# A hybrid decoder layer on 8 cores: input RMSNorm interleaved with the K and V projections, weight loads reordered

## Chip, cores and metric

The kernel runs on the 8 cores of one Trainium2 chip, one program for all. Each core computes 2048 tokens of the output and, for the attention window and the pooling, also normalises and projects the 2048 tokens before them (the halo). The cores don't talk to one another; they share the chip's memory. The metric is device microseconds of the slowest core.

## What is computed

One decoder layer: a token mixer (dilated windowed attention beside causal pooling), a cross-attention into 256 memory tokens, and a SwiGLU feed-forward part. The change touches the first part, up to the queries:

```python
def rms_norm(x, g):
    y = x * lax.rsqrt(jnp.mean(x * x, axis=-1, keepdims=True) + EPS)
    return y * g

def parallel_mixer(xn, cos, sin, w_in, q_norm_g, k_norm_g, ...):
    q, k, v, u = split(xn @ w_in)              # 12 query heads, 4 key, 4 value heads of 128; u: 512
    q = rope_partial(rms_norm(q, q_norm_g), cos, sin) * (HEAD_DIM ** -0.5)
    k = rope_partial(rms_norm(k, k_norm_g), cos, sin)   # rotates the first 32 of 128
    ...                                        # attention of q on k, v
    pooled = pool_mixer(u, pool_w, pool_scale) # trailing means over 2, 4, 8, 16 positions minus the token
    return jnp.concatenate([attn, pooled], axis=-1) @ w_out

h = h + parallel_mixer(rms_norm(h, mix_norm_g), cos, sin, ...)
```

## The kernel before

Everything lies transposed: features on the 128 partitions, tokens along the free axis, in blocks of 512 tokens. A core has eight blocks, 0 to 3 of the halo and 4 to 7 of its own. A block of x is 2 MB in float32 (8 chunks `kc` of 128 features).

The order of the work is the order in which the Python code emits it. The class `Prog` keeps one list of instructions for each engine; an instruction waits for the last writers and readers of the keys it names, and each engine takes its list strictly in order. SP's list holds the loads of x, of the positions, and small copies; POOL's list holds its own arithmetic and, between it, the weight loads (`WLOAD`, float32 in memory to bf16 on the core). `P.barrier()` makes every engine wait for all that has been emitted. `DMA` at line 306, `WLOAD` at 309, matmuls at 268, ScalarE (`ACT`) at 279, two-operand arithmetic (`TT`) at 282 on VectorE or POOL, scaled multiplies (`STT`) at 291 on VectorE, copies (`CP`) at 297: these helper lines are the ones that the profile shows.

The stages up to the queries are:

- Start: constants, two x tiles (`xst`, two buffers), the positions in eight small loads, and from these the tables `sin_all` and `cos_all`. Barrier.
- RMSNorm of the eight blocks (`rms_block`). For each chunk ScalarE squares it and TensorE sums it over the partitions with a matmul with ones; then Ln and Exp give the scale and VectorE multiplies the eight chunks (`xn`). Barrier.
- Pooling: weights `w_in_d[0]` and `w_in_d[1]` are loaded, 16 groups of eight matmuls give u, VectorE and POOL add shifted copies, 16 matmuls and copies give `pooled`. Barrier.
- K, then V (`proj_phase`): a unit is one block and one head. `st0` does its eight matmuls, `st1` (one unit later) the head's RMSNorm for K (Square, a sum on TensorE, Ln, Exp, a multiply) or one copy for V, `st2` (two units later) the rotation for K: a matmul with `Rm`, a product with sin on VectorE (`t1`), a product with cos on POOL (`t2`) and the add on POOL. `load_cs` brings a block's cos and sin rows to 32 partitions by four copies `arena<-arena` on SP's queue. All four write the same key, so each waits for the one before; there are two such buffers. Barrier.
- Q: three groups of 16 units, as for K, of the blocks 4 to 7. Barrier, then attention.

Of the kernel before, what the change touches and what calls it, by code (L numbers as in the profile page):

```python
# [16 lines left out]
TOK = 2048  # L17
# [209 lines left out]
def _build_program_inner():  # L227
# [20 lines left out]
    with es:  # L248
# [123 lines left out]
        xst = [view(R_C, 4096, F32), view(R_C + 16 * KB, 4096, F32)]  # L372
# [30 lines left out]
        sqb = [view(R_G + i * KB, 512, BF16) for i in range(2)]  # L403
        sdr = [view(R_G + 2 * KB + i * 2 * KB, 512, F32) for i in range(2)]

        def rms_block(src_kc, dst_kc, gcol0, tagsrc, tagdst, uid, ps_bank=7):
            for kc in range(8):
                s = sqb[kc % 2]
                ACT(s, src_kc(kc), AF.Square, [tagsrc], [("sq", kc % 2)])
                MM(psb[ps_bank][:, :], ones, s, kc == 0, kc == 7, [("sq", kc % 2), "ones"], [("ps", ps_bank)])  # L410
            sd = sdr[uid % 2]
            ACT(sd, psb[ps_bank][:, :], AF.Ln, [("ps", ps_bank), "cols_eps"], [("sdr", uid % 2)], bias=col(C_EPS), scale=1.0 / D)
            ACT(sd, sd, AF.Exp, [("sdr", uid % 2)], [("sdr", uid % 2)], scale=-0.5)
            for kc in range(8):
                STT(dst_kc(kc), src_kc(kc), col(gcol0 + kc), sd, ALU.mult, ALU.mult,
                    [tagsrc, ("sdr", uid % 2), "cols"], [tagdst(kc)])

        for b in range(8):
            xs = xst[b % 2]
            if b >= 2:  # L420
                DMA("sp", xs.rearrange("p (k t) -> p k t", k=8), xT_v[:, :, 512 * b:512 * b + 512], (), [("xst", b % 2)])
            rms_block(lambda kc, xs=xs: xs[:, kc * 512:(kc + 1) * 512],
                      lambda kc, b=b: xn_blk(b, kc), C_MIX, ("xst", b % 2),
                      lambda kc, b=b: ("xn", b, kc), b, ps_bank=6 + b % 2)
# [25 lines left out]
        for ch in range(4):  # L450
            CP("dve", u_nat[:, ch * NU: ch * NU + 16], psb[4][:, ch * 16:(ch + 1) * 16], [("ps", 4)], [("u", ch)])
        for g in range(4):
            ug = u_nat[:, g * NU:(g + 1) * NU]
            cur, ckey = ug, ("u", g)
            vfrom = 0
            bufs = [tmpA, tmpB]
            eng = "pool" if g == 1 else "dve"
            for lvl in range(g + 1):
                s = 1 << lvl
                nxt = bufs[lvl % 2]  # L460
                nkey = ("ptmp", lvl % 2)
                v2 = vfrom + s
                TT(eng, nxt[:, v2:NU], cur[:, v2:NU], cur[:, v2 - s:NU - s], ALU.add, [ckey], [nkey])
                cur, ckey, vfrom = nxt, nkey, v2
            w = float(1 << (g + 1))
            STT(d_bf[:, g * TOK:(g + 1) * TOK], cur[:, 16:NU], 1.0 / w, ug[:, 16:NU], ALU.mult, ALU.subtract,
                [ckey, ("u", g)], [("d", g)])
            t16 = view(R_C + 67 * KB, 16, F32)
            TT("dve", t16, cur[:, 16:32], cnt[:, g * 16:(g + 1) * 16], ALU.mult, [ckey, "cnt"], ["t16"])
            TT("dve", d_bf[:, g * TOK: g * TOK + 16], t16, ug[:, 16:32], ALU.subtract, ["t16", ("u", g)], [("d", g)])  # L470
        for g in range(4):
            for tb in range(4):
                bank = (g * 4 + tb) % 4
                MM(psb[bank][:, :], poolw[:, g * 128:(g + 1) * 128], d_bf[:, g * TOK + tb * 512: g * TOK + tb * 512 + 512],
                   True, True, ["poolw", ("d", g)], [("ps", bank)])
# [13 lines left out]
        def load_cs(b):
            i = cs_state["n"] % 2  # L490
            cs_state["n"] += 1
            Cb, Sb = CSb[i]
            for half in range(2):
                DMA("sp", Cb[16 * half:16 * half + 16, :], cos_all[16 * b:16 * b + 16, :], ["cos_all"], [("cs", i)])
                DMA("sp", Sb[16 * half:16 * half + 16, :], sin_all[16 * b:16 * b + 16, :], ["sin_all"], [("cs", i)])
            return i

        unit_ctr = {"n": 0}

        def proj_phase(wi, blocks, kind, dest_fn, gcol):  # L500
            if wi + 1 <= 5:
                WLOAD(wbuf[(wi + 1) % 2], w_in_d[wi + 1], [("wbuf", (wi + 1) % 2)])
            wb = wbuf[wi % 2]
            units = []
            for b in blocks:
                for h in range(4):
                    units.append((b, h, None))
            cs_of = {}

            def st0(u, n):  # L510
                b, h, _ = u
                if kind == "qk" and h == 0:
                    cs_of[b] = load_cs(b)
                bank = n % 3
                for kc in range(8):
                    MM(psb[bank][:, :], wb[:, kc * 512 + h * 128: kc * 512 + h * 128 + 128], xn_blk(b, kc),
                       kc == 0, kc == 7, [("wbuf", wi % 2), ("xn", b, kc)], [("ps", bank)])

            def st1(u, n):
                b, h, csi = u  # L520
                bank = n % 3
                dest, dkey = dest_fn(b, h)
                if kind == "v":
                    CP("act" if n % 2 == 0 else "dve", dest, psb[bank][:, :], [("ps", bank)], [dkey])
                    return
                s = sqb[n % 2]
                ACT(s, psb[bank][:, :], AF.Square, [("ps", bank)], [("sq", n % 2)])
                sb = 3 + n % 2
                MM(psb[sb][:, :], ones, s, True, True, [("sq", n % 2), "ones"], [("ps", sb)])
# [3 lines left out]
                STT(dest, psb[bank][:, :], col(gcol), sd, ALU.mult, ALU.mult,  # L533
                    [("ps", bank), ("sdr", n % 2), "cols", "cols_qs"], [dkey])

            def st2(u, n):
                if kind == "v":
                    return
                b, h, _ = u
                csi = cs_of[b]  # L540
                dest, dkey = dest_fn(b, h)
# [9 lines left out]
            n = len(units)
            for i in range(n + 2):
                if i < n:
                    st0(units[i], i)
                if 0 <= i - 1 < n:
# [4 lines left out]
        proj_phase(1, range(8), "qk", lambda b, h: (KT[:, h * 4096 + b * 512: h * 4096 + b * 512 + 512], ("KT", h, b)), C_K)  # L560
        proj_phase(2, range(8), "v", lambda b, h: (VT[:, h * 4096 + b * 512: h * 4096 + b * 512 + 512], ("VT", h, b)), None)
# [481 lines left out]
```

How the kernel before makes its waits and increments, by code:

```python
            def run_stream(e, eh):  # L147
                known = {}
                nw = 0
                for o in self.streams[e]:
                    waits = {}
                    for d in o.deps:
                        key = id(d.sem)
                        if known.get(key, 0) >= d.val:
                            continue
                        if key not in waits or waits[key][1] < d.val:
                            waits[key] = (d.sem, d.val)
                    if o.is_dma and o.prev_val > 0:
                        key = id(o.sem)
                        if known.get(key, 0) < o.prev_val:
                            if key not in waits or waits[key][1] < o.prev_val:
                                waits[key] = (o.sem, o.prev_val)
                    for key, (s, v) in waits.items():
                        eh.wait_ge(s, v)
                        known[key] = v
                        nw += 1
                    if o.emit is None:
                        continue
                    ins = o.emit(eh)
                    if o.is_dma:
                        ins.then_inc(o.sem, 16)
                    elif o.needs_inc:
                        ins.then_inc(o.sem, 1)
                if e == "sp":
                    for o in final_wait_ops:
                        if known.get(id(o.sem), 0) < o.val:
                            eh.wait_ge(o.sem, o.val)
                            known[id(o.sem)] = o.val
                stats[e] = (len(self.streams[e]), nw)
```

## Time and profile before

| | |
|---|---|
| median of 3 runs | 1462.02 us (1461.82 to 1463.94) |
| profiled execution, its own time | 1462.12 us |
| its span (slowest core, core 4) | 1460.6 us |
| spans of the 8 cores | 1445.9 to 1460.6 us |
| TensorE busy | 1123.8 us (77%) |
| VectorE, ScalarE, POOL busy | 538.0, 499.9, 291.5 us |

The stages of core 4, in us from the start of the span: start to 45, RMSNorm to 141, pooling to 224, K to 313, V to 373, Q to 520, attention to 737, the output projection to 797, cross-attention to some 970, feed-forward to the end. The share of busy time is a mean over stages that have different limits, so the rows below are read by stretch.

### The profile page before, as it was taken

To read this page: it belongs to the slowest core of one execution; us is meant where nothing else is said; L and a number is where in the kernel's file an instruction comes from. 1 tells how busy PE (TensorE), PEld (TensorE's weight loads), DVE (VectorE), ACT (ScalarE), POOL (GpSimd) and SP (SyncE) were. 2 spreads that over 40 slices of the span, in tenths; PEclk is the share of its full clock that TensorE was granted. 3 is DMA by queue.
4 is the path that set the end of the run, shared out by engine and by line. 5 is a ranking of instruction groups with operands and counts; after the bars stand their busy time and mean duration, and the time that the engine had idled before them with its cause. 6 is when DMAs were issued, how large, how long until landed. Compare 5 with 4: busy or idle time off the path is not lost.

```text
span 1460.6 us, 17934 instructions; the slowest of 8 cores (1445.9 to 1460.6 us)
## 1 busy us (share of the span) xinstructions
PE 1123.8 (77%) x5501; PEld 526.3 (36%) x5584; DVE 538.0 (37%) x831; ACT 499.9 (34%) x891; POOL 291.5 (20%) x284
## 2 busy tenths in 40 slices
PE   0242818989888946766787477789999998999999
PEld 0000303334333345655633122234444443444444
DVE  0444173531344436656733262462212113112111
ACT  0453115741455734554500466732111004111100
POOL 0000015960488843222200000000000000000000
PEclk9999958999999967767989669989999998999999
DMA  5253202010220030000071600033447470535643
GB/s 133 74 156 124 49 0 41 14 34 1 40 40 13 10 59 1 2 1 1 2 230 30 114 1 0 1 58 58 68 78 121 96 152 22 83 64 86 109 107 88
DMA packets 47947, 86.20 MB, mean 59 GB/s; under 512 B 3184, under 2 KB 12656, under 8 KB 47856
## 3 DMA queue, kind: packets, MB, share of 16 engines
q0 software_dynamic: 26560, 47.52, 19.8%
q1 hardware_dynamic: 21296, 37.55, 8.5%
q8 instruction: 48, 0.79, 0.2%
q14 instruction: 43, 0.35, 0.1%
HBM read 121.56 MB, written 8.39 MB: 89 GB/s over the span
## 4 chain that ended last, share of the span: by engine, by line
PE 65%; ACT 11%; DVE 8%; DMA 7%; issue 5%; POOL 3%; ACTq 0%; SPq 0%; DVEq 0%; POOLq 0%
PE ps L268 63%; ACT arena L279 11%; DVE arena L282 4%; POOL arena L282 3%; DVE arena L291 3%; DMA arena<-xT 2%; DMA arena<-pos 2%; PE ps L271 2%; DMA arena<-w_ckv_t 1%; DVE arena L297 1%; DMA arena<-w_in_t 1%; ACTq L164 0%; ACT L279 0%; DVEq L164 0%; DMA arena<-arena 0%
## 5 line engine op out<-in xcount | busy, mean ns | idle before, releaser
L268 PE MATMUL ps<-arena 128*128 128x512 bf16 (+2 forms) x5225 | 1099.6, 365 | 271.2 <-ACT arena L279 156.6
L268 PEld LDWEIGHTS ps<-arena 128*128 128x128 bf16 x5308 | 505.3, 105 | 863.4 <-issue 433.8
L279 ACT ACTIVATE arena<-ps 128x256 bf16<-128x256 f32 (+3 forms) x474 | 240.1, 516 | 471.8 <-PE ps L268 416.2
L282 POOL TENSOR_TENSOR arena<-arena 32x512 f32<-32x512 bf16 (+3 forms) x234 | 257.3, 1111 | 246.7 <-ACT arena L279 153.8
L282 DVE TENSOR_TENSOR arena<-ps,arena 128x512 f32<-128x512 f32 (+2 forms) x256 | 195.8, 780 | 204.2 <-PE ps L268 185.5
L279 ACT ACTIVATE arena<-arena 128x512 f32<-128x512 f32 (+4 forms) x279 | 174.8, 652 | 242.6 <-PE ps L268 89.9
L282 DVE TENSOR_TENSOR arena<-arena,ps 128x512 bf16<-128x512 f32 x88 | 60.5, 688 | 235.8 <-PE ps L268 233.0
L291 DVE SCALAR_TENSOR_TENSOR arena<-arena 128x512 bf16<-128x512 f32 (+3 forms) x142 | 100.7, 774 | 111.9 <-ACT arena L279 103.3
L291 DVE SCALAR_TENSOR_TENSOR arena<-ps,arena 128x512 bf16<-128x512 f32 (+1 forms) x100 | 74.0, 740 | 166.4 <-ACT arena L279 158.4
L279 ACT ACTIVATE arena<-ps,arena 128x512 f32<-128x512 f32 (+2 forms) x133 | 89.0, 679 | 119.3 <-PE ps L268 110.3
L309 POOL DMA_DIRECT2D arena<-w_gu_t x22 | 16.3, 745 | 472.2 <-PE ps L268 302.2
L282 DVE TENSOR_TENSOR arena<-arena 128x256 bf16<-128x256 bf16 (+7 forms) x155 | 67.1, 460 | 40.5 <-ACT arena L279 38.5
L271 PE MATMUL ps<-arena 128*128 128x128 bf16 x276 | 28.4, 257 | 62.2 <-DVE arena L297 35.1
L297 DVE COPY arena<-ps 128x512 f32<-128x512 f32 (+3 forms) x64 | 39.4, 636 | 78.6 <-PE ps L268 40.8
L309 POOL DMA_DIRECT2D arena<-w_in_t x6 | 4.6, 774 | 221.8 <-DVE arena L291 138.4
L271 PEld LDWEIGHTS ps<-arena 128*128 128x128 bf16 x276 | 22.1, 136 | 67.0 <-issue 67.0
L309 POOL DMA_DIRECT2D arena<-w_d_t x8 | 7.1, 888 | 125.1 <-PE ps L268 106.3
L297 DVE CAST arena<-ps 128x512 bf16<-128x512 f32 x16 | 11.1, 692 | 46.7 <-PE ps L268 46.7
L279 ACT ACT_TABLE_LOAD x5 | 6.4, 1283 | 46.7 <-DVE arena L282 41.8
L286 DVE TENSOR_SCALAR arena<-arena 128x1 f32<-128x1 f32 (+2 forms) x5 | 1.6, 330 | 35.3 <-DMA arena<-pos 32.2
L309 POOL DMA_DIRECT2D arena<-w_ckv_t x2 | 1.5, 776 | 60.3 <-issue 60.3
L309 POOL DMA_DIRECT2D arena<-w_out_t x2 | 1.6, 778 | 1.6 <-issue 1.6
(11 smaller groups left out, 5.6 us busy)
## 6 DMA issues: line engine op xcount, KB each, us to landing
arena<-w_gu_t POOLq DMA_DIRECT2D x22, 1024.0 KB, 8.4
arena<-xT SPq DMA_DIRECT2D x8, 2048.0 KB, 11.4
arena<-w_d_t POOLq DMA_DIRECT2D x8, 1408.0 KB, 16.4
arena<-xT SPq DMA_DIRECT2D x8, 1024.0 KB, 17.5
outT<-arena SPq DMA_DIRECT2D x32, 256.0 KB, 2.5
arena<-w_in_t POOLq DMA_DIRECT2D x6, 1024.0 KB, 8.5
arena<-arena SPq DMA_DIRECT2D x80, 32.0 KB, 1.9
arena<-w_out_t POOLq DMA_DIRECT2D x2, 1024.0 KB, 12.0
```

The lines of the kernel that those rows point to most:

```text
L268: P.op("pe", lambda e: e.matmul(out, lhsT=lhsT, rhs=rhs, start=start, stop=stop), r, w)
L271: P.op("pe", lambda e: e.transpose(out=out, in_=in_, identity=ident), r, w)
L279: P.op("act", lambda e: e.activation(out=out, in_=in_, func=func, **kw), r, w)
L282: P.op(eng, lambda e: e.tensor_tensor(out=out, in0=in0, in1=in1, op=op), r, w)
L286: P.op(eng, lambda e: e.tensor_scalar(out=out, in0=in0, scalar1=s1, scalar2=None, op0=op0), r, w)
L291: P.op("dve", lambda e: e.scalar_tensor_tensor(out=out, in0=in0, scalar=scalar, in1=in1, op0=op0, op1=op1), r, w)
L297: P.op(eng, lambda e: e.tensor_copy(out=out, in_=in_), r, w)
L309: return P.dma("pool", lambda e: e.dma_start(out=out, in_=in_, max_dma_last_dim=4096), (), w)
```

## The change

The blocks' RMSNorm no longer stands ahead as a stage. Block 0 is normalised first; then K and V units of a block are emitted together, four K and four V, and between the units of block b stand pieces of block b+1's RMSNorm (`hooks`): two Squares and sums after each K unit, Ln and Exp and two multiplies after the first V unit, two multiplies after each further one. The load of x for block b+1, from block 2 on, is emitted in the first of these pieces. The weights of K and V are loaded at the very start, to the two weight buffers; the pooling weights (`w_in_d[0]`) after the last V unit; the pooling stage comes after K and V, ahead of Q. The x tiles lie where Q and `pooled` come later, since K and V now fill the place that they had.

Smaller parts: the rotation's add goes from POOL to VectorE, for K and for Q; `t2` has one buffer instead of two; `load_cs` has one pair of buffers during K and V and two during Q; all RMSNorms of blocks share one scale buffer `rsd` instead of two; the pooling keeps its result in u's place, with a small extra copy for each group.

```diff
+        WLOAD(wbuf[1], w_in_d[1], [("wbuf", 1)])
+        WLOAD(wbuf[0], w_in_d[2], [("wbuf", 0)])
+        xst = [view(R_E, 4096, F32), view(R_F, 4096, F32)]
...
-        def rms_block(src_kc, dst_kc, gcol0, tagsrc, tagdst, uid, ps_bank=7):
+        def rms_steps(src_kc, dst_kc, gcol0, srckeys, tagdst, bank=RMS_BANK):
+            steps = []
             for kc in range(8):
+                def f(kc=kc):
+                    s_ = rsq[kc % 2]
+                    ACT(s_, src_kc(kc), AF.Square, srckeys, [("rsq", kc % 2)])
+                    MM(psb[bank][:, :], ones, s_, kc == 0, kc == 7, [("rsq", kc % 2), "ones"], [("ps", bank)])
+                steps.append(f)
...
+        cs_state = {"n": 0, "nbuf": 1}
+        def load_cs(b):
+            i = cs_state["n"] % cs_state["nbuf"]
...
-                TT("pool", dest[0:32, :], t1[0:32, :], t2[0:32, :], ALU.add, [("t1", n % 2), ("t2", n % 2)], [dkey])
+                TT("dve", dest[0:32, :], t1[0:32, :], t2[0:32, :], ALU.add, [("t1", n % 2), "t2"], [dkey])
...
             for i in range(n + 2):
                 if i < n:
                     st0(units[i], i)
+                    for f in hooks.get(i, ()):
+                        f()
                 if 0 <= i - 1 < n:
                     st1(units[i - 1], i - 1)
...
+                if nb_ >= 2:
+                    steps.append(lambda nb_=nb_: DMA("sp", xst[nb_ % 2].rearrange("p (k t) -> p k t", k=8),
+                                                     xT_v[:, :, 512 * nb_:512 * nb_ + 512], (), [("xst", nb_ % 2)]))
+                steps += x_rms_steps(nb_)
...
+                for j in range(8):
+                    per[j // 2].append(sq[j])
+                per[4].append(ln)
+                for j in range(8):
+                    per[4 + j // 2].append(st[j])
...
+        WLOAD(wbuf[1], w_in_d[0], [("wbuf", 1)])
...
         P.barrier()
...
+        WLOAD(wbuf[0], w_in_d[3], [("wbuf", 0)])
```

SP's queue before, from the last position load into the K stage. `xT` are the x tiles, `arena<-arena` the copies of cos and sin rows, `d_sp_n` the semaphores of SP's own transfers; s_act, s_dve and s_pool are those of ScalarE, VectorE and POOL:

```order
L306 DMA arena<-pos 16x512 [waits d_sp_11]
L306 DMA arena<-xT 128x8x512 [waits s_act_0,s_dve_0,s_pool_0,d_pool_1,d_pool_0,d_sp_11,d_sp_3,d_sp_2,d_sp_1,d_sp_0]
L306 DMA arena<-xT 128x8x512 [waits s_act_0,s_dve_0]
L306 DMA arena<-xT 128x8x512 [waits d_sp_12,s_act_0,s_dve_0]
L306 DMA arena<-xT 128x8x512 [waits d_sp_13,s_act_0,s_dve_0]
L306 DMA arena<-xT 128x8x512 [waits d_sp_14,s_act_0,s_dve_0]
L306 DMA arena<-xT 128x8x512 [waits d_sp_15,s_act_0,s_dve_0]
L306 DMA arena<-arena 16x512 [waits s_pe_0,s_act_0,s_dve_0,d_sp_17,d_sp_16,s_pool_0,d_pool_3,d_pool_2]
L306 DMA arena<-arena 16x512 [waits d_sp_18]
```

SP's queue of the change: the end of block 0's copies, those of block 1, the x load of block 2, those of block 2, the x load of block 3:

```order
L306 DMA arena<-arena 16x512 [waits d_sp_14]
L306 DMA arena<-arena 16x512 [waits d_sp_15,s_dve_0,s_pool_0]
L306 DMA arena<-arena 16x512 [waits d_sp_16]
L306 DMA arena<-arena 16x512 [waits d_sp_17]
L306 DMA arena<-arena 16x512 [waits d_sp_18]
L306 DMA arena<-xT 128x8x512 [waits s_act_0]
L306 DMA arena<-arena 16x512 [waits d_sp_19,s_dve_0,s_pool_0]
L306 DMA arena<-arena 16x512 [waits d_sp_1]
L306 DMA arena<-arena 16x512 [waits d_sp_2]
L306 DMA arena<-arena 16x512 [waits d_sp_3]
L306 DMA arena<-xT 128x8x512 [waits s_act_0]
```

The x loads, which stood in one row ahead of all copies, now stand one by one, each behind four copies whose first waits for VectorE and POOL.

ScalarE before, two of the eight blocks in the RMSNorm stage (ps6 and ps7 hold the sums; a row with x6 stands for six Squares):

```order
L279 ACTIVATE arena<-arena 128x512 [waits d_sp_12]
L279 ACTIVATE arena<-arena 128x512
L279 ACTIVATE arena<-arena 128x512 [waits s_act_0,s_pe_0] x6
L279 ACTIVATE arena<-ps6,arena 128x512 [waits s_pe_0,s_dve_0]
L279 ACTIVATE arena<-arena 128x512 [waits s_act_0]
L279 ACTIVATE arena<-arena 128x512 [waits d_sp_13]
```

ScalarE of the change, from the last V copy of block 0 into block 1 (d_sp_0 is the x load of block 2; ps0 to ps2 hold units, ps3 and ps4 the sums of a K unit):

```order
L279 ACTIVATE arena<-ps0 128x512 [waits s_pe_0]
L279 ACTIVATE arena<-arena 128x512 [waits d_sp_0]
L279 ACTIVATE arena<-arena 128x512
L279 ACTIVATE arena<-arena 128x512 [waits s_act_0,s_pe_0] x2
L279 ACTIVATE arena<-ps2 128x512
L279 ACTIVATE arena<-ps3,arena 128x512 [waits s_pe_0,s_dve_0]
L279 ACTIVATE arena<-arena 128x512 [waits s_act_0]
L279 ACTIVATE arena<-arena 128x512 x2
L279 ACTIVATE arena<-ps0 128x512
```

The Squares of the next block, which wait for its x, now stand ahead of the Square, Ln and Exp of this block's first K unit.

## Rows read from the trace of the kernel before

**Rows 1.** The chain of waits, pieces by start: start us, us, what.

```profile
3.07 19.86 DMA arena<-pos
...
341.15 10.74 PE ps L268 x49
```

**Rows 2.** Busy us (x instructions) of PE, PEld, DVE, ACT, POOL; PEclk, DMA share, GB/s.

```profile
3.00:21.00 18.00, 0.00 (x0) 0.00 (x0) 0.15 (x1) 0.00 (x0) 0.04 (x2) 1.00 0.96 249
...
54.70:141.40 86.70, 30.42 (x55) 5.85 (x56) 43.12 (x64) 41.06 (x70) 0.00 (x0) 1.00 0.49 146
...
141.40:158.00 16.60, 5.61 (x20) 2.31 (x21) 0.49 (x1) 0.60 (x1) 1.50 (x2) 1.00 0.76 126
...
224.20:313.00 88.80, 80.17 (x313) 29.66 (x319) 41.47 (x62) 57.78 (x96) 71.47 (x61) 0.96 0.13 25
...
230.00:232.00 2.00, 2.00 (x10) 0.83 (x8) 0.00 (x0) 0.69 (x2) 0.00 (x0) 0.91 1.14 220
...
313.00:372.50 59.50, 58.24 (x252) 25.86 (x257) 12.38 (x19) 9.55 (x16) 6.27 (x6) 0.95 0.11 18
...
421.00:424.00 3.00, 3.00 (x9) 1.08 (x8) 0.68 (x1) 0.00 (x0) 2.80 (x3) 0.50 0.06 14
```

**Rows 3.** Timeline, RMSNorm of block 0: start us, us, engine, instruction, count, idle before.

```profile
45.27 1.15 ACT L279 ACTIVATE arena<-arena 128x512 bf16<-128x512 f32 x2 [0.92 <-ACT arena L279]
...
54.70 5.39 DVE L291 SCALAR_TENSOR_TENSOR arena<-arena 128x512 bf16<-128x512 f32 x8 [11.07 <-ACT arena L279]
```

**Rows 4.** The x loads of 55 to 141 us: who waited for them, time to landing.

```profile
  ACT arena L279: 26.1, 5
...
DMA to landing us min/median/max: 8.4/10.3/12.8
```

**Rows 5.** Timeline, one unit of the K stage.

```profile
240.18 0.58 ACT L279 ACTIVATE arena<-ps 128x512 bf16<-128x512 f32 x1
...
241.43 0.69 ACT L279 ACTIVATE arena<-ps,arena 128x512 f32<-128x512 f32 x1 [0.67 <-PE ps L268]
242.21 0.63 ACT L279 ACTIVATE arena<-arena 128x512 f32<-128x512 f32 x1
242.44 2.38 POOL L282 TENSOR_TENSOR arena<-arena 32x512 bf16<-32x512 f32 x2 [0.20 <-POOL arena L282]
242.74 0.58 ACT L279 ACTIVATE arena<-ps 128x512 bf16<-128x512 f32 x1
242.94 0.75 DVE L291 SCALAR_TENSOR_TENSOR arena<-ps,arena 128x512 bf16<-128x512 f32 x1 [1.23 <-ACT arena L279]
...
243.61 0.67 DVE L282 TENSOR_TENSOR arena<-ps,arena 32x512 f32<-32x512 f32 x1
...
244.89 2.47 SPq L306 DMA_DIRECT2D arena<-arena  x2
...
503.94 0.51 SPq L306 DMA_DIRECT2D arena<-arena  x1
```

**Rows 6.** Timeline, the start of the second group of Q.

```profile
420.17 8.09 PE L268 MATMUL ps<-arena 128*128 128x512 bf16 x26 [2.56 <-DVE arena L291]
...
424.27 0.60 ACT L279 ACTIVATE arena<-ps 128x512 bf16<-128x512 f32 x1 [5.10 <-PE ps L268]
```

**Rows 7.** Timeline of the pooling stage; the last row: weight loads w_in, all six.

```profile
152.39 7.82 PE L268 MATMUL ps<-arena 128*128 128x512 bf16 x29 [18.88 <-DMA arena<-w_in_t]
...
183.53 2.30 DVE L282 TENSOR_TENSOR arena<-arena 128x2063 f32<-128x2063 f32 x1
...
221.53 2.42 ACT L279 ACTIVATE arena<-ps,arena 128x512 bf16<-128x512 f32 x4 [9.77 <-PE ps L268]
...
DMA to landing us min/median/max: 8.2/8.5/14.9
```

**Rows 8.** Timeline, the end of V and the end of Q.

```profile
371.86 0.69 DVE L297 CAST arena<-ps 128x512 bf16<-128x512 f32 x1 [2.76 <-PE ps L268]
...
516.40 2.37 POOL L282 TENSOR_TENSOR arena<-arena 32x512 bf16<-32x512 f32 x2 [0.20 <-POOL arena L282]
518.97 1.25 POOL L282 TENSOR_TENSOR arena<-arena 32x512 bf16<-32x512 f32 x1 [0.20 <-POOL arena L282]
```

More of the change, by code:

```diff
@@ L418, in _build_program_inner @@
-        for b in range(8):
[L419 to L424, printed above, removed]
+        SCR = R_G
+        sqb = [view(SCR + i * KB, 512, BF16) for i in range(2)]
@@ new lines, in _build_program_inner @@
+        sdr = [view(SCR + 2 * KB + i * 2 * KB, 512, F32) for i in range(2)]
+        t1b = [view(SCR + 6 * KB + i * 2 * KB, 512, F32) for i in range(2)]
+        t2b = [view(SCR + 10 * KB, 512, F32)]
+        CSb = [(view(SCR + 12 * KB, 512, F32), view(SCR + 14 * KB, 512, F32)),
+               (view(SCR + 16 * KB, 512, F32), view(SCR + 18 * KB, 512, F32))]
+        rsq = [view(SCR + 16 * KB + i * KB, 512, BF16) for i in range(2)]
+        rsd = view(SCR + 18 * KB, 512, F32)
+        RMS_BANK = 7
@@ new lines, in rms_block @@
+        def rms_block(src_kc, dst_kc, gcol0, srckeys, tagdst, uid=0, ps_bank=RMS_BANK):
+            for f in rms_steps(src_kc, dst_kc, gcol0, srckeys, tagdst, bank=ps_bank):
+                f()
+        cs_state = {"n": 0, "nbuf": 1}
+        def load_cs(b):
+            i = cs_state["n"] % cs_state["nbuf"]
+            cs_state["n"] += 1
+            Cb, Sb = CSb[i]
+            for half in range(2):
+                DMA("sp", Cb[16 * half:16 * half + 16, :], cos_all[16 * b:16 * b + 16, :], ["cos_all"], [("cs", i)])
+                DMA("sp", Sb[16 * half:16 * half + 16, :], sin_all[16 * b:16 * b + 16, :], ["sin_all"], [("cs", i)])
+            return i
@@ new lines, in x_rms_steps, with run_units, st0, st1 @@
+        def x_rms_steps(b):
+            xs = xst[b % 2]
+            return rms_steps(lambda kc, xs=xs: xs[:, kc * 512:(kc + 1) * 512], lambda kc, b=b: xn_blk(b, kc), C_MIX,
+                             [("xst", b % 2)], lambda kc, b=b: ("xn", b, kc))
+        def run_units(units, wsel, dest_fn, gcol_fn, kind_fn, hooks):
+            cs_of = {}
+            def st0(u, n):
+                b, h, tag = u
+                if kind_fn(tag) == "qk" and (b, tag) not in cs_of:
+                    cs_of[(b, tag)] = load_cs(b)
+                wb, wkey = wsel(tag)
+                bank = n % 3
+                for kc in range(8):
+                    MM(psb[bank][:, :], wb[:, kc * 512 + h * 128: kc * 512 + h * 128 + 128], xn_blk(b, kc),
+                       kc == 0, kc == 7, [wkey, ("xn", b, kc)], [("ps", bank)])
+            def st1(u, n):
+                b, h, tag = u
+                bank = n % 3
+                dest, dkey = dest_fn(b, h, tag)
+                if kind_fn(tag) == "v":
+                    CP("act" if n % 2 == 0 else "dve", dest, psb[bank][:, :], [("ps", bank)], [dkey])
+                    return
+                s_ = sqb[n % 2]
+                ACT(s_, psb[bank][:, :], AF.Square, [("ps", bank)], [("sq", n % 2)])
+                sb = 3 + n % 2
+                MM(psb[sb][:, :], ones, s_, True, True, [("sq", n % 2), "ones"], [("ps", sb)])
+                sd = sdr[n % 2]
+                ACT(sd, psb[sb][:, :], AF.Ln, [("ps", sb), "cols_eps"], [("sdr", n % 2)], bias=col(C_EPS), scale=1.0 / 128)
+                ACT(sd, sd, AF.Exp, [("sdr", n % 2)], [("sdr", n % 2)], scale=-0.5)
+                STT(dest, psb[bank][:, :], col(gcol_fn(tag)), sd, ALU.mult, ALU.mult,
+                    [("ps", bank), ("sdr", n % 2), "cols", "cols_qs"], [dkey])
+            def st2(u, n):
+                b, h, tag = u
+                if kind_fn(tag) == "v":
+                    return
+                csi = cs_of[(b, tag)]
+                dest, dkey = dest_fn(b, h, tag)
+                Cb, Sb = CSb[csi]
+                rb = 5 + n % 2
+                MM(psb[rb][:, :], Rm, dest, True, True, [dkey, "cb"], [("ps", rb)])
+                t1 = t1b[n % 2]
+                t2 = t2b[0]
+                TT("dve", t1[0:32, :], psb[rb][0:32, :], Sb[0:32, :], ALU.mult, [("ps", rb), ("cs", csi)], [("t1", n % 2)])
+                TT("pool", t2[0:32, :], dest[0:32, :], Cb[0:32, :], ALU.mult, [dkey, ("cs", csi)], ["t2"])
+                TT("dve", dest[0:32, :], t1[0:32, :], t2[0:32, :], ALU.add, [("t1", n % 2), "t2"], [dkey])
+            n = len(units)
+            for i in range(n + 2):
+                if i < n:
+                    st0(units[i], i)
+                    for f in hooks.get(i, ()):
+                        f()
+                if 0 <= i - 1 < n:
+                    st1(units[i - 1], i - 1)
+                if 0 <= i - 2 < n:
+                    st2(units[i - 2], i - 2)
@@ L435, in _build_program_inner @@
+        u_g = [view(o, NU, F32) for o in u_off]
+        d_g = [view(o, TOK, BF16) for o in u_off]
+        tmpA = view(R_G, NU, F32)
+        tmpB = view(R_G + 8256, NU, F32)
+        t16 = view(R_G + 2 * 8256, 16, F32)
         ev = 0
@@ L489, in load_cs @@
[L489 to L529, printed above, removed]
-                sd = sdr[n % 2]
-                ACT(sd, psb[sb][:, :], AF.Ln, [("ps", sb), "cols_eps"], [("sdr", n % 2)], bias=col(C_EPS), scale=1.0 / 128)
-                ACT(sd, sd, AF.Exp, [("sdr", n % 2)], [("sdr", n % 2)], scale=-0.5)
[L533 to L541, printed above, removed]
-                Cb, Sb = CSb[csi]
-                rb = 5 + n % 2
-                MM(psb[rb][:, :], Rm, dest, True, True, [dkey, "cb"], [("ps", rb)])
-                t1 = t1b[n % 2]
-                t2 = t2b[n % 2]
-                TT("dve", t1[0:32, :], psb[rb][0:32, :], Sb[0:32, :], ALU.mult, [("ps", rb), ("cs", csi)], [("t1", n % 2)])
-                TT("pool", t2[0:32, :], dest[0:32, :], Cb[0:32, :], ALU.mult, [dkey, ("cs", csi)], [("t2", n % 2)])
-                TT("pool", dest[0:32, :], t1[0:32, :], t2[0:32, :], ALU.add, [("t1", n % 2), ("t2", n % 2)], [dkey])
[L551 to L555, printed above, removed]
-                    st1(units[i - 1], i - 1)
-                if 0 <= i - 2 < n:
-                    st2(units[i - 2], i - 2)
@@ L560, in _build_program_inner @@
[L560 to L567 removed]
+        cs_state["nbuf"] = 2
```

109 lines of the change are left out of this document (60 added, 49 removed).

## The prediction

> **What bounds the kernel now.** I read the start of the chain of waits first. It runs through the position loads: the first lands 19.86 us after its issue, because it lies in SP's queue behind two 2 MB tiles of x [rows 1]. The busy time by stretch comes next [rows 2]. From 54.7 to 141.4 us, the RMSNorm of the input, TensorE has 55 small matmuls in 86.7 us. K takes 88.8 us and V 59.5 us with TensorE nearly full. So the RMSNorm stage is the gap that the change goes for. Who waits in it: ScalarE 26.1 us, five times, for x [rows 4]; a tile of x takes 8.4 to 12.8 us from issue to landing, 10.3 in the median [rows 4]. In the K stage one unit takes 2.56 us [rows 5]: ScalarE starts Square at 240.18, must wait for TensorE's sum before Ln at 241.43, does Exp at 242.21 and begins the next Square at 242.74. TensorE's ten matmuls would need 10 x 0.219 = 2.2 us (49 in 10.74 us in the V stage) [rows 1], so ScalarE and its round trip set K's pace, not TensorE.
>
> **The change part by part.** All times are those of the profiled execution: 1462.1 us, span 1460.6; its median is the same within 0.1 us. I follow one time line and compare at the end of V, 371.86 + 0.69 = 372.55 us before [rows 8].
>
> *Two weight loads moved to the start.* They join the two x tiles in the first microseconds, where the 16 DMA engines are already busy for 0.96 of 3 to 21 us [rows 2]. The same two loads kept the engines busy for 0.76 of 16.6 us = 12.6 us when they ran alone [rows 2]. The positions lie behind x, and x now shares the engines, so the first barrier moves by 12.6 us. Bounds: 0 (if x is always served first) and 14.9 (the slower of the two loads alone [rows 7]). I take 12.6, since engines at 0.96 leave no room. The Trainium skill, page "DMA: Bandwidth & Descriptors", section "Anatomy of one DMA", gives 2.0 us plus the bytes over 436 GB/s for such a load; two loads of 2 MB would then be some 9.6 us of transfer, an estimate, and the total 3 us less. The row, measured on this very load, has 12.6, so I stay with it.
>
> *RMSNorm of block 0 alone.* From 45.27 (first Square) to 54.70 is 9.43 us, then eight multiplies in 5.39 [rows 3], with the first unit's matmuls behind them. After that the loop below stands as if x of block 1 had landed 14.5 us after the barrier: 45.27 + 12.6 + 14.5 = 72.4 us.
>
> *The interleaved loop, blocks 1 to 6.* Here I expect the time to go. The order of SP shows four table copies for block b, then x for block b+1, in one queue. There is one pair of cos/sin buffers now, so the copies for b wait until the last rotation of block b-1 has read them; x waits behind them, though its own buffer has long been free. And the Squares of x(b+1) come in ScalarE's and TensorE's order right after the first unit of block b. So each x load is issued some five units before it is needed and takes longer than these. I follow one turn from x landing (0):
> 1. Square pair and their two sums on TensorE: 0.53 + 1.25 = 1.8 [rows 5].
> 2. TensorE has idled some 12 us by then and is at half clock: a unit's nine matmuls took 424.27 - 420.17 = 4.1 us, 0.44 each, with the clock at 0.50 [rows 2, 6]. Eight matmuls and three sums: 1.8 + 11 x 0.44 = 6.6, Ln of K0 at 6.75.
> 3. From one Ln to the next ScalarE needs 0.78 to Exp, 0.53, two Squares of x at 0.53, and 1.25 for Square to Ln: 3.62 [rows 5]. Ln of K1 at 10.4, of K2 at 14.0. Before K3 come the block's own Ln and Exp in place of two Squares: 3.87, Ln of K3 at 17.9. By then TensorE is at full clock (0.91 of 230 to 232 us, some 7 us after K's start at 224.2) [rows 2], and not late.
> 4. Ln to VectorE's multiply 1.51 (241.43 to 242.94): 19.4 [rows 5].
> 5. VectorE in order: that multiply 0.67, rotation product of K2 0.67, the add that POOL did before, two RMSNorm multiplies 1.35, rotation product of K3 0.67. The add has no row on VectorE; 0.67 as for the product of the same 32x512 [rows 5], its bounds are nothing and the 1.2 it takes on POOL (2.38 for two [rows 5]), which moves a turn by -0.7 or +0.5. The tables are free at 23.5; POOL's product, 1.2 us after the add, is done before.
> 6. Four copies, each waiting for the one before: 1.96 apart (two issues in 2.47 us, one of them 0.51) [rows 5]. The fourth is issued at 23.5 + 5.9, x behind it at 29.9.
> 7. x lands 10.3 later [rows 4]: 40.2 us a turn.
>
> Bounds of a turn: 36.2 (x in 8.4, and no half clock, 2.2 less) and 43 (x in 12.8 and 0.3 more at VectorE). Six turns, x(2) to x(7): 241.2 us, so x(7) lands at 313.6.
>
> *The end of the loop.* VectorE's four last RMSNorm multiplies and a V copy end at +27.5, the first unit of block 7 at +27.7. Without RMSNorm, K units go at 2.56 again: Ln of K0 at +29.85, of K3 at +37.5, its multiply to +39.75, K2's product and add to +41.1, POOL's last product to +42.4. Only then does POOL reach the load of the pooling weights, which lands 8.5 us later (median [rows 7]): +51, while V has ended near +44. This wait of 7 us stands where the old order also waited for these weights, ahead of 152.39 [rows 7]. With a barrier of about 1.3 and the projection's own 183.53 - 152.39 = 31.1 us [rows 7], VectorE begins the pooling sums at 313.6 + 83.4 = 397.0. The pooling chain, 183.53 to 221.53 + 2.42, is 40.4 us [rows 7]; four more small copies at most 0.2 each, 0.8. It ends at 438.2, where before V ended at 372.55: **65.7 us later**.
>
> *Q.* Its start follows the pooling stage at half clock instead of V at full clock: nine matmuls at 0.44 in place of 0.22, 2 us at most; I take 1. The add leaves POOL for VectorE: POOL's last run of add, product, add from 516.40 to 520.22 [rows 8] becomes product and add, 2 us less. Between, POOL's two operations (2.38 of 2.56 us) are halved, which gains nothing, as ScalarE sets the pace; VectorE, at 1.42 of 2.56 us plus 0.67, stays below it. The single t2 buffer makes POOL wait for VectorE's add, a unit's distance of 2.56 for 1.2 + 0.67 of work: nothing. The one scale buffer of the later RMSNorms costs nothing where its multiplies (5.39) end before the next eight Squares do (they and the sums fill most of the 9.43 above). The later stages are unchanged.
>
> Sum: 65.7 + 1 - 2 = 64.7 on 1462.1, **1527 us**.
>
> **The rivals.** (a) *The overlap works*: x is there when its Squares come. Then a turn is 26.6 us (first matmuls of the next block at 27.7, less the offset of step 1), six turns 82 us less: **1445 us**, faster by 17. For it: TensorE and ScalarE have room, and two x buffers exist. Against: SP's order, in which the x buffer does not decide but the tables do. It decides where x is issued some 14 us earlier in the turn.
> (b) *TensorE sets the turn, ScalarE's passes lie beneath it*: 56 matmuls between x and the last rotation at 0.219 = 12.3, plus 1.5: the tables are free at 13.8 instead of 23.5; 6 x 9.7 = 58 less: **1469 us**. Against: the 2.56 us of K in which TensorE already waits for ScalarE [rows 5].
> (c) *The half clock stays through the block*: 56 x 0.44 = 24.6, plus about 3.4 around it, so the tables are free at 28: 6 x 4.5 more, **1554 us**. The Trainium skill, page "TensorE: Matmul & The Clock Gate", section "Loop structure matters more than you think", warns of just this loop, a long DMA wait between bursts of matmuls, after which they run at the low clock. The trace agrees for the first 7 us after a pause and not beyond [rows 2]: (c) needs the clock not to return in the 23 us of work of a turn.
>
> **How the numbers follow.** Forecast 0.78, (a) 0.08, (b) 0.07, (c) 0.07. The range of the forecast: turns at 36.2 to 43 give -24 and +17, the start -8 (the x tiles served first for most of the time) and +2, the tail 2 more: 1495 to 1548, which leaves out (a), (b) and (c) and about holds 8 in 10. A measurement of this kernel tells 0.2%, 3 us, from no change. Faster is (a), 0.08; within 0.2% a part of (b), 0.03; slower 0.89.
>
> **What would show it.** In the profile after: ScalarE waiting for x once a block, six times some 12 us; SP issuing x about 30 us after the previous x landed, each time right behind a run of four copies; the clock at 0.50 for a part of each turn; the first barrier near 58 us; TensorE waiting some 7 us for weights before the pooling projection; Q's stages near 147 us together. I am wrong if x is issued while a block's first K units run, or if ScalarE's waits for x are under 4 us; then (a) or (b) is the case.

## The result and the profile after

The median went from 1463.06 us (1460.61 to 1465.90) to **1526.94 us** (1525.39 to 1529.58), eight runs each: a ratio of 1.0439, 95% interval 1.0426 to 1.0452, slower by 64 us. The profiled execution took 1524.69 us. The forecast was 1527 in a range of 1495 to 1548. Three sets of runs below had one run each in which the cores of one die showed a lower granted clock and the time was 3 to 10% longer; these are left out of the medians and ranges.

The page of the kernel after: its span, the busy time of the engines, and the slices (38.1 us each) of TensorE and its granted clock; then ScalarE's group with the largest wait.

```profile
span 1523.1 us, 17847 instructions; the slowest of 8 cores (1508.9 to 1523.1 us)
...
PE 1135.1 (75%) x5584; PEld 531.3 (35%) x5584; DVE 593.0 (39%) x915; ACT 496.8 (33%) x891; POOL 207.4 (14%) x204
...
PE   0255555577368895676669558688999998999999
...
PEclk9988888898669996777789868998999998999999
...
L279 ACT ACTIVATE arena<-arena 128x512 f32<-128x512 f32 (+4 forms) x279 | 173.6, 651 | 315.4 <-DMA arena<-xT 99.5
```

TensorE's busy time is within 1% of before's (1123.8 us, 1135.1 now). Six slices of 5, from 76 to 305 us, where K, V and RMSNorm lie together, are neither a gap nor full, and the clock reads 0.8 in them, 0.9 in the two slices before. ScalarE waits 99.5 us for x, where the RMSNorm stage of before had 26.1 [rows 4].

SP's queue, timeline from 30 us: start us, us, engine, instruction, count. The four-fold runs are the copies of cos and sin rows, `arena<-xT` the x loads.

```profile
60.53 44.19 SPq L306 DMA_DIRECT2D arena<-arena  x8
104.81 0.54 SPq L306 DMA_DIRECT2D arena<-xT  x1
139.06 6.30 SPq L306 DMA_DIRECT2D arena<-arena  x4
145.46 0.54 SPq L306 DMA_DIRECT2D arena<-xT  x1
```

ScalarE, timeline: the Squares that wait for x; the idle time before each stands in brackets. Four of the six.

```profile
115.69 1.15 ACT L279 ACTIVATE arena<-arena 128x512 bf16<-128x512 f32 x2 [18.19 <-DMA arena<-xT]
...
154.10 1.15 ACT L279 ACTIVATE arena<-arena 128x512 bf16<-128x512 f32 x2 [15.95 <-DMA arena<-xT]
...
193.97 1.15 ACT L279 ACTIVATE arena<-arena 128x512 bf16<-128x512 f32 x2 [17.84 <-DMA arena<-xT]
...
308.13 1.15 ACT L279 ACTIVATE arena<-arena 128x512 bf16<-128x512 f32 x2 [15.86 <-DMA arena<-xT]
```

Read together they give one turn: x lands (115.69), the tables come free 23.4 us later (139.06), the copies take 6.4 (to 145.46), x takes 8.6, and the next Squares start at 154.10. That is 38.4 us, and five turns take 308.13 - 115.69 = 192.4, 38.5 in the mean. In each, ScalarE stands still for 16 to 18 us.

What follows in one stretch, timeline of the kernel after: POOL's load of the pooling weights, TensorE's wait for it and its projection, the pooling sums, the end of the pooling stage and of Q.

```profile
350.34 0.81 POOL L309 DMA_DIRECT2D arena<-w_in_t  x1
...
358.90 1.00 PE L268 MATMUL ps<-arena 128*128 128x16 bf16 x32 [7.33 <-DMA arena<-w_in_t]
361.80 30.25 PE L268 MATMUL ps<-arena 128*128 128x512 bf16 x128 [1.91 <-issue]
...
393.81 2.86 DVE L282 TENSOR_TENSOR arena<-arena 128x2063 f32<-128x2063 f32 x3
...
433.76 2.42 ACT L279 ACTIVATE arena<-ps,arena 128x512 bf16<-128x512 f32 x4 [10.11 <-PE ps L268]
...
582.98 0.68 DVE L282 TENSOR_TENSOR arena<-arena 32x512 bf16<-32x512 f32 x1 [0.86 <-POOL arena L282]
```

Q may start at 436.18, where before it could at 372.55 [rows 8]: 63.6 us later. It takes 147.5 us against 147.7 [rows 8]. Over all eight cores, by the time at which the output weights are loaded, attention begins 63.4 us later than before, and the stages from there on take the same (attention with output projection 274.2 us against 275.2, cross-attention 171.5 against 171.7, feed-forward 488.2 in both). The whole loss stands ahead of Q.

### The profile page after: what moved, and what is told of

Its sections match the earlier page's. It is cut to its first block, busy times and chain, and to the rows that moved or that the text cites. A ratio compares the mean times of both kernels' runs of the same rounds, so it can differ in the third digit from the quotient of the medians.

```text
span 1523.1 us, 17847 instructions; the slowest of 8 cores (1508.9 to 1523.1 us)
## 1 busy us (share of the span) xinstructions
PE 1135.1 (75%) x5584; PEld 531.3 (35%) x5584; DVE 593.0 (39%) x915; ACT 496.8 (33%) x891; POOL 207.4 (14%) x204
## 4 chain that ended last, share of the span: by engine, by line
PE 59%; ACT 13%; DMA 12%; DVE 8%; issue 6%; POOL 2%; SPq 0%; ACTq 0%; DVEq 0%; POOLq 0%
PE ps L268 58%; ACT arena L279 13%; DVE arena L282 5%; DMA arena<-xT 3%; DMA arena<-pos 3%; DMA arena<-arena 3%; DVE arena L291 2%; POOL arena L282 2%; PE ps L271 2%; DMA arena<-w_ckv_t 1%; DVE arena L297 1%; DMA arena<-w_in_t 1%; ACTq L164 0%; SPq L306 0%; ACT L279 0%
## 5 line engine op out<-in xcount | busy, mean ns | idle before, releaser
L268 PE MATMUL ps<-arena 128*128 128x512 bf16 (+3 forms) x5308 | 1110.5, 367 | 323.7 <-ACT arena L279 197.2
L279 ACT ACTIVATE arena<-arena 128x512 f32<-128x512 f32 (+4 forms) x279 | 173.6, 651 | 315.4 <-DMA arena<-xT 99.5
L282 POOL TENSOR_TENSOR arena<-arena 32x512 f32<-32x512 bf16 (+3 forms) x154 | 173.3, 1127 | 574.6 <-ACT arena L279 232.5
L282 DVE TENSOR_TENSOR arena<-arena 128x256 bf16<-128x256 bf16 (+6 forms) x235 | 121.0, 531 | 65.9 <-ACT arena L279 39.8
L297 DVE CAST arena<-arena 128x16 bf16<-128x16 f32 (+2 forms) x6 | 4.7, 787 | 1.0 <-DVE arena L291 0.5
```

Source lines behind the costliest of these rows:

```text
L268: P.op("pe", lambda e: e.matmul(out, lhsT=lhsT, rhs=rhs, start=start, stop=stop), r, w)
L279: P.op("act", lambda e: e.activation(out=out, in_=in_, func=func, **kw), r, w)
L282: P.op(eng, lambda e: e.tensor_tensor(out=out, in0=in0, in1=in1, op=op), r, w)
L297: P.op(eng, lambda e: e.tensor_copy(out=out, in_=in_), r, w)
```

## The experiments

The theory: x waits in SP's queue behind copies that must wait for the last rotation of the block before; that makes each turn 38.5 us instead of some 26. The rivals: x is slow for another reason (the loads, or ScalarE's place for the Squares), TensorE's cold clock or the work itself sets the turn, and the add on VectorE matters. Times are medians. The ratios are to runs of before taken beside each series: 1465.12 us for the first four kernels, 1462.79 for the last three. The kernel after was measured beside runs of before at 1463.06, so differences from its 1526.94 are uncertain by some 2 us.

**x issued ahead of the tables.** The kernel after, with the x load of block b+2 emitted after the first unit of block b, into the buffer that has just come free. Copies, buffers and Squares stay as they are.

```diff
+                if b + 2 < 8:
+                    per[0].append(lambda nx=b + 2: DMA("sp", xst[nx % 2]..., xT_v[:, :, 512 * nx:512 * nx + 512], (), [("xst", nx % 2)]))
                 if nb_ >= 2:
-                    per[0].append(steps[0]); k0 = 1
+                    k0 = 1
```

> The changed kernel, but the load of x for block b+2 is emitted after the first unit of block b, one block earlier; its tile is free by then. Nothing else differs, the table copies and the order of the Squares stay. Forecast's theory (x is late because it stands behind the table copies that wait for the last rotation): x has landed when its Squares come, a turn shrinks from 38.6 us to 24.4 to 26.6, six turns 72 to 85 us less: 1442 to 1455 us, and ScalarE's waits for x (99.5 us) vanish. Rival, the transfer itself or the memory is the limit: x lands as late, 1515 to 1527. Rival, ScalarE's passes or the half clock set the turn by themselves: the wait for x goes but the turn stays above 33 us, 1490 or more.

Measured: **1455.0 us** (1453.01 to 1457.10), 0.9931 of before [0.9912, 0.9950], 72 us below the change. SP's queue of this kernel, timeline:

```profile
96.14 6.42 SPq L306 DMA_DIRECT2D arena<-arena  x4
102.72 0.46 SPq L306 DMA_DIRECT2D arena<-xT  x1
120.98 6.34 SPq L306 DMA_DIRECT2D arena<-arena  x4
```

The same kernel, one stretch of 120 us: busy us and instructions of PE, PEld, DVE, ACT, POOL, then clock, DMA share, GB/s:

```profile
130.00:250.00 120.00, 90.67 (x372) 36.29 (x371) 69.78 (x106) 64.90 (x114) 32.94 (x20) 0.97 0.27 75
```

The copies come every 24.8 us (in other turns 26.5, mean 25.5) instead of every 38.5, no instruction waits for x, and the clock stays at 0.97. Each x is still issued right behind four copies, but a whole block ahead of its use, so its landing ends nothing. Six turns shorter by 13 would be 78 us; 73 came off ahead of attention. Rival (a) of the prediction is thereby built: it had put its time at 1445 with turns of 26.6. The turns came out 1.1 shorter still, which would take off 6.6 more; that 1455 was measured all the same has in it the start, 3 us longer than forecast (below), and on the slowest core 4.6 us more than after the change between the last table copies and the first pooling sum (248.52 to 316.01, against 330.87 to 393.81). The rest isn't taken apart.

**Two pairs of tables.** x stays where the change puts it; the cos and sin rows get a second pair of buffers during K and V, so that the copies need not wait for the block before. To make room, `t1` has one buffer there.

```diff
-        cs_state = {"n": 0, "nbuf": 1}
+        cs_state = {"n": 0, "nbuf": 2, "nt1": 1}
+        CSq = CSb
+        CSb = [CSq[0], (view(SCR + 8 * KB, 512, F32), view(SCR + 20 * KB, 512, F32))]
...
-                t1 = t1b[n % 2]
+                ti = n % cs_state["nt1"]
+                t1 = t1b[ti]
...
```

> The changed kernel with two pairs of cos/sin buffers in K and V (room made by one t1 buffer); x stays where the change emits it, behind the copies. Forecast's theory: the copies for block b+1 then wait for a rotation one block older, x behind them is issued most of a block earlier, so the time falls as with x emitted earlier: 1442 to 1458 us. Rival, it is the place of x in the order that counts and not the single buffer: no change, 1525 to 1529. Should the two kernels differ by more than 10 us, SP's queue holds more than these copies.

Measured: **1457.05 us** (1455.22 to 1457.85), 0.9943 of before [0.9927, 0.9959]; it cannot be told apart from the kernel with x ahead. SP's queue, timeline:

```profile
94.78 6.38 SPq L306 DMA_DIRECT2D arena<-arena  x4
101.32 0.46 SPq L306 DMA_DIRECT2D arena<-xT  x1
119.63 6.51 SPq L306 DMA_DIRECT2D arena<-arena  x4
```

Here the copies run a block early and take x along. Two edits that share nothing but the link "tables, then x, in one queue" give the same 70 us back. This shows the cause: the wait of the one table pair, passed on to x by SP's order. The place of the Squares in ScalarE's list, which neither edit touches, makes ScalarE wait for x no longer once x is there; whether another place would gain anything wasn't tried.

**Eight copies instead of four.** Each pair of copies is issued twice during K and V, to see whether the copies lie on the path in full.

```diff
-            for half in range(2):
+            for half in (range(2) if cs_state["nbuf"] == 2 else (0, 1, 0, 1)):
```

> The changed kernel with each block's four table copies of K and V issued twice, eight in a row. Forecast's theory: the copies stand on the path of each turn, four more at 1.96 us make it 7.8 us longer, six turns 47 us, and the last block's rotations wait for some 6 more: 1572 to 1580 us. Rival (the x tile's own readers or the memory hold x): at most 3 us more.

Measured: **1581.21 us** (1579.31 to 1583.91), 54.3 above the change and just above what was expected. Timeline of one turn, ScalarE's Squares and SP's copies:

```profile
123.77 1.15 ACT L279 ACTIVATE arena<-arena 128x512 bf16<-128x512 f32 x2 [25.74 <-DMA arena<-xT]
...
148.11 14.09 SPq L306 DMA_DIRECT2D arena<-arena  x8
162.29 0.54 SPq L306 DMA_DIRECT2D arena<-xT  x1
...
170.62 1.15 ACT L279 ACTIVATE arena<-arena 128x512 bf16<-128x512 f32 x2 [23.85 <-DMA arena<-xT]
```

Eight copies take 14.1 us, four 6.3: 7.8 more, and just that much longer is ScalarE's wait (23.85 against 15.95). Each copy that is added lengthens the turn by its whole time; by the same chain the four dependent copies of 32 KB cost each turn of the change their 6.4 us in full.

**The weight loads behind the barrier.** The loads of the K and V weights go from the very start to just behind the first barrier.

```diff
-        WLOAD(wbuf[1], w_in_d[1], [("wbuf", 1)])
-        WLOAD(wbuf[0], w_in_d[2], [("wbuf", 0)])
         xst = [view(R_E, 4096, F32), view(R_F, 4096, F32)]
...
         stop_here(0, [(sin_all, 512), (cos_all, 512)])
+        WLOAD(wbuf[1], w_in_d[1], [("wbuf", 1)])
+        WLOAD(wbuf[0], w_in_d[2], [("wbuf", 0)])
```

> The changed kernel with the two weight loads of K and V put after the first barrier instead of at the start. Forecast's theory: the position loads no longer share the engines with them and the first barrier returns from 60.9 to 45.3 us; K's weights then land 11 to 12 us after it, about when the first matmul wants them (10.4 us after it), so 13 to 15.6 us less: 1511 to 1514 us. Rival, the barrier moved for another reason: 1527.

Measured: **1518.82 us** (1517.83 to 1520.80), 8.1 below the change, less than expected. Timeline of ScalarE's first Squares and of the first unit:

```profile
47.23 1.15 ACT L279 ACTIVATE arena<-arena 128x512 bf16<-128x512 f32 x2 [0.92 <-ACT arena L279]
...
59.69 9.16 PE L268 MATMUL ps<-arena 128*128 128x512 bf16 x29 [5.92 <-DMA arena<-w_in_t]
```

The first Square comes 13.7 us earlier than after the change (47.23 against 60.91), as expected; the first unit then waits 5.92 us for its weights, which the x loop takes up again: x(7) lands at 293.92, 14.2 earlier. In the mean over the cores only 11.3 of it are left when attention starts, and later stages that the edit doesn't touch are 2 us longer. Where these 3 and 2 us went stays open.

**Positions first.** The kernel with x ahead, and in SP's queue the eight position loads ahead of the two x tiles, each with a key of its own.

```diff
-        for b in range(2):
-            DMA("sp", xst[b]..., xT_v[:, :, 512 * b:512 * b + 512], (), [("xst", b)])
...
         for c in range(8):
-            DMA("sp", posb[16 * c:16 * c + 16, :], ..., (), ["posb"])
+            DMA("sp", posb[16 * c:16 * c + 16, :], ..., (), [("posb", c)])
+        for b in range(2):
+            DMA("sp", xst[b]..., xT_v[:, :, 512 * b:512 * b + 512], (), [("xst", b)])
...
```

> The kernel with x emitted a block earlier, and the eight position loads put ahead of the two x tiles on SP's queue, each with a key of its own so that none waits for the one before. The weight loads stay at the start. Theory (the start is a queue: positions behind x, x beside the weights): the tables are done long before the transfers, the first barrier then waits only for x and the weights, which in the changed kernel had landed when the first position did, at 38.5 us; it falls from 60.9 to 38 to 40 us, and the time from 1455 to 1433 to 1435. Rival, the chain of eight position loads with its arithmetic (22 us after x) is the start by itself: 1450 or more.

Measured: **1430.44 us** (1425.90 to 1439.71), 0.976 of before [0.9725, 0.9796], some 3 us below the expected 1433 to 1435. Timeline: SP's position loads, ScalarE's last table operations and its first Squares:

```profile
1.96 3.84 SPq L306 DMA_DIRECT2D arena<-pos  x8
...
20.15 1.21 ACT L279 ACTIVATE arena<-arena 128x512 f32<-128x512 f32 x2
...
37.48 1.15 ACT L279 ACTIVATE arena<-arena 128x512 bf16<-128x512 f32 x2 [16.12 <-DMA arena<-xT]
```

The position loads are issued within 4 us, the tables are done at 21.4, and now x itself is late. That it is the two weight loads that hold it up, the next kernel shows.

**The same, and the weights behind the barrier.** The edits of the last two kernels together.

```diff
-        WLOAD(wbuf[1], w_in_d[1], [("wbuf", 1)])
-        WLOAD(wbuf[0], w_in_d[2], [("wbuf", 0)])
...
         stop_here(0, [(sin_all, 512), (cos_all, 512)])
+        WLOAD(wbuf[1], w_in_d[1], [("wbuf", 1)])
+        WLOAD(wbuf[0], w_in_d[2], [("wbuf", 0)])
```

> The same, and the weight loads of K and V after the first barrier. Theory: the barrier now waits only for the two x tiles, some 22 to 25 us; K's weights land 12 us after it, 2 us later than the first matmul could start. 33 to 36 us less than with x a block earlier alone: 1419 to 1423 us. Rival, the weights then cost more at the first unit than they give at the start: not below the kernel with the loads at the start (1433).

Measured: **1418.89 us** (1416.22 to 1425.28), 0.970 of before [0.9659, 0.9741]. It beats both kernels, before by some 44 us. Timeline: ScalarE's first Squares and POOL's weight loads:

```profile
24.68 1.15 ACT L279 ACTIVATE arena<-arena 128x512 bf16<-128x512 f32 x2 [5.81 <-DMA arena<-xT]
...
25.21 1.49 POOL L309 DMA_DIRECT2D arena<-w_in_t  x2 [22.17 <-issue]
```

The first Square comes at 24.68 us, where before had 45.27 [rows 3] and the change 60.91. So the interleaving pays once its two costs, the place of x behind the tables and the start, are taken away. Not all of the 44 us are the interleaving's: before, too, has its positions behind x, and the first Square alone comes 20.6 us earlier here than there. That leaves some 23 us for the interleaving, an estimate from these rows; before with only its positions put first wasn't built.

**The add on VectorE, alone.** The kernel before, with the rotation's add moved from POOL to VectorE and nothing else.

```diff
-                TT("pool", dest[0:32, :], t1[0:32, :], t2[0:32, :], ALU.add, [("t1", n % 2), ("t2", n % 2)], [dkey])
+                TT("dve", dest[0:32, :], t1[0:32, :], t2[0:32, :], ALU.add, [("t1", n % 2), ("t2", n % 2)], [dkey])
```

> The kernel before with only the rotation's add moved from POOL to VectorE. Forecast's theory: ScalarE sets the pace of K and Q, so a unit stays at 2.56 us and only the drain at the end of Q is 2 us shorter: 1461, no measurable change. Rival, POOL's 2.38 us for a unit set the pace: K and Q's 80 units become faster by 0.1 us or more each, 8 us or more.

Measured, in a single run: **1466.66 us**, before beside it 1462.79. A window of the K stage, busy us as above:

```profile
224.00:313.00 89.00, 76.43 (x318) 29.28 (x317) 75.41 (x94) 57.77 (x96) 36.51 (x32) 0.96 0.12 24
```

ScalarE's first and last Ln of K, timeline: two rows of the kernel before, then two of this one.

```profile
231.21 0.69 ACT L279 ACTIVATE arena<-ps,arena 128x512 f32<-128x512 f32 x1 [2.62 <-PE ps L268]
...
310.84 0.69 ACT L279 ACTIVATE arena<-ps,arena 128x512 f32<-128x512 f32 x1 [0.67 <-PE ps L268]
...
228.86 0.69 ACT L279 ACTIVATE arena<-ps,arena 128x512 f32<-128x512 f32 x1 [2.56 <-PE ps L268]
...
309.45 0.69 ACT L279 ACTIVATE arena<-ps,arena 128x512 f32<-128x512 f32 x1 [0.67 <-DVE arena L291]
```

From the first Ln to the last K takes 79.6 us before and 80.6 here, though POOL's busy time is halved (36.5 against 71.5 [rows 2]) and VectorE's nearly doubled. POOL doesn't set K's pace, and the rival that the add gains 8 us or more is out.

## Why the prediction was right, point by point

| step | forecast | measured |
|---|---|---|
| weight loads at the start: first Square later by | 12.6 | 15.6 (60.91) |
| x(2) lands | 112.6 | 115.69 |
| tables free after x has landed | 23.5 | 23.4 |
| x issued after that landing | 29.9 | 29.8 |
| x lands after its issue | 10.3 | 8.6 |
| one turn | 40.2 | 38.5 (mean) |
| ScalarE's wait for x, each | some 12 | 16 to 18 |
| x(7) lands | 313.6 | 308.1 |
| TensorE's wait for the pooling weights | 7 | 7.33 |
| x(7) to the first pooling sum | 83.4 | 85.7 |
| pooling sums to the end of the stage | 41.2 | 42.4 |
| end of pooling against end of V before | +65.7 | +63.6 |
| Q against before | -1 | -0.2 |

The mechanism held at each link, but that the time was right within a microsecond is luck: several small misses cancel. Five of its turns were too long by 1.7 each (-8.6), the start too short (+3.0), the tail too short (+3.4), and Q gained 0.2 where 1 was forecast (+0.8). ScalarE's waits were longer than forecast in a shorter turn: its last operation of a block ended 22.5 us after the landing (137.55 + 0.60), so 16 were left of 38.4. They end with the landing and don't move it.

*The start* is the term with the largest miss: 15.6, just beyond the bound of 14.9. Chain of waits of the kernel after: start us, us, what.

```profile
3.07 35.45 DMA arena<-pos
```

The first position load lands after 35.45 us instead of 19.86 [rows 1]. I had priced the two loads at the time they took alone. Put among two others, they delayed everything behind them by 3 us more. The page of the Trainium skill that I cited would have put the start 3 us earlier, so the trace speaks against that estimate the more.

*The turn* missed mainly in one term: I took the median landing of before's x loads, 10.3 [rows 4]. The x loads of the kernel after, issue to landing:

```profile
DMA to landing us min/median/max: 8.3/8.4/10.8
```

The lower end of [rows 4], 8.4, was the right row for five of the six; x(2) took 10.8. Why is not shown. The x loads of before were in flight in pairs (issued at 60.17 and 67.80, 85.71 and 94.11, 109.90 and 117.60), and here each goes alone; but with x ahead each goes alone too, and on four cores they took 10.5 to 11.3 (last section).

*The cold clock* did what the row of Q's start [rows 6] said. Windows of the kernel after, around the landing at 115.69, and one of the pooling projection (columns as above):

```profile
108.00:112.00 4.00, 0.00 (x0) 0.00 (x0) 0.00 (x0) 0.00 (x0) 0.00 (x0) 0.50 0.93 255
118.00:120.00 2.00, 2.00 (x6) 0.67 (x5) 0.00 (x0) 0.78 (x2) 0.00 (x0) 0.50 0.00 0
120.00:122.00 2.00, 2.00 (x9) 0.76 (x8) 0.00 (x0) 0.12 (x1) 0.00 (x0) 0.74 0.00 0
122.00:124.00 2.00, 1.50 (x8) 0.56 (x6) 0.61 (x1) 1.91 (x4) 0.00 (x0) 1.00 0.00 0
...
358.90:393.80 34.90, 31.24 (x160) 13.93 (x160) 6.04 (x12) 4.78 (x8) 0.74 (x1) 0.89 0.19 31
```

TensorE works at half clock (0.50) for some 5 us after x has landed and at full clock from 122. Rival (c), half clock through the block, falls by these rows. The rule of the Trainium skill ("TensorE: Matmul & The Clock Gate", section "Loop structure matters more than you think") that a long DMA wait ahead of a burst costs the clock agrees with the first two of them.

*The work of a turn* went as its steps say. ScalarE's Ln of K0 to K3 and what follows them, timeline:

```profile
121.88 0.69 ACT L279 ACTIVATE arena<-ps,arena 128x512 f32<-128x512 f32 x1 [3.10 <-PE ps L268]
...
125.48 0.69 ACT L279 ACTIVATE arena<-ps,arena 128x512 f32<-128x512 f32 x1 [0.67 <-PE ps L268]
...
129.08 0.69 ACT L279 ACTIVATE arena<-ps,arena 128x512 f32<-128x512 f32 x1 [0.67 <-PE ps L268]
...
132.94 0.69 ACT L279 ACTIVATE arena<-ps,arena 128x512 f32<-128x512 f32 x1 [0.67 <-PE ps L268]
...
134.46 0.75 DVE L291 SCALAR_TENSOR_TENSOR arena<-ps,arena 128x512 bf16<-128x512 f32 x1 [0.35 <-ACT arena L279]
...
135.97 0.68 DVE L282 TENSOR_TENSOR arena<-arena 32x512 bf16<-32x512 f32 x1 [0.17 <-DVE arena L282]
136.57 1.40 DVE L291 SCALAR_TENSOR_TENSOR arena<-arena 128x512 bf16<-128x512 f32 x2
136.85 2.14 POOL L282 TENSOR_TENSOR arena<-arena 32x512 f32<-32x512 bf16 x1 [1.72 <-DVE arena L282]
137.90 0.67 DVE L282 TENSOR_TENSOR arena<-ps,arena 32x512 f32<-32x512 f32 x1
```

The Ln's are 3.60, 3.60 and 3.86 apart; the forecast had 3.62 and 3.87. So ScalarE's chain, a unit and two Squares at a time, paces the block, and rival (b), TensorE as the pace, falls: it had the tables free at 13.8 after the landing, and they came free at 23.4. One detail of step 5 was wrong: the last reader of the tables is not VectorE (137.90 + 0.67 = 138.57) but POOL (136.85 + 2.14 = 138.99), and SP's copies start at 139.06. POOL's product took 2.14 where I had 1.2. The miss is 0.4 us, and the Ln's, 0.6 early, hid it.

*The tail*: the projection of the pooling, with its barrier, took 393.81 - 358.90 = 34.9 us against 32.4. Part of that is a gap of 1.91 us between its first 32 small matmuls and the others (the row at 361.80), and part that TensorE began at half clock: 0.89 is the mean, 0.50 the clock until 366 us, with six matmuls in 2 us. Before's projection ran at the full rate earlier: it began at 152.39 and had eight matmuls in 154 to 156. The clock of 1.00 that [rows 2] gives for it doesn't fit its first four, which took 1.6 us, so I go by the matmuls. *Q* lost nothing and gained nothing; the 2 us that I gave to the add's leaving POOL did not show in the kernel with that edit alone, whose attention began 2 us later, not earlier, than before's (a single run, at 1466.66 within the 1461.36 to 1469.86 of before's own runs beside it).

## What to carry to other kernels

A load that is issued "early" in a program isn't early if its queue is held by something that waits for late work: read the queue's order, not the code's. Before stages are interleaved, list what each small dependent transfer waits for, and move big prefetches ahead of them or give the small ones a second buffer; either gave 70 us here. Loads that are moved should be priced at their new place with what stands behind them, not by the time that they took alone: here 15.6 us instead of 12.6.

## What the runs showed of the hardware

VectorE and POOL hold one another up in these rows, where both work from SBUF to SBUF. POOL's product takes 1.15 us alone and 2.14 when it meets two of VectorE's multiplies (the row at 136.85): these end at 137.97, and POOL some 1.0 later, at 138.99. Beside the add on VectorE it is the add that stretches, from 0.68 (the row at 135.97) to 1.15. The timeline of the kernel with the add alone moved, in the Q stage:

```profile
480.19 1.16 POOL L282 TENSOR_TENSOR arena<-arena 32x512 f32<-32x512 bf16 x1 [1.35 <-DVE arena L291]
...
480.74 1.15 DVE L282 TENSOR_TENSOR arena<-arena 32x512 bf16<-32x512 f32 x1 [0.17 <-DVE arena L282]
```

The product, begun first, keeps its 1.16 and ends at 481.35; the add, begun within it, ends 0.54 after that. The Trainium skill, page "SBUF — State Buffer", section "SBUF: two separate sides", states an exclusive lock on a port pair that the two engines share, held for a whole instruction. The second pair of rows agrees with it; the first agrees only in part: the product, begun within the first multiply, ended about its own time after the second.

The same 2 MB load of x lands at different speeds on different cores of one run. With x ahead it took 8.4 to 8.8 us in the median on four cores and 10.5 to 11.3 on the four others; with the change, 8.2 to 8.5 on all. What sorts the cores wasn't tried.
